# A longer, earlier-started pacing of the samples' recurrence in the projection stage

**Profiler page.** How to read it: one execution, slowest core, us unless ns; L and a number is a source line. 1 busy time by engine, 2 the same in 40 slices (tenths; PEclk the granted TensorE clock), 3 DMA queues, 4 the chain that set the end, 5 groups by cost and what they waited for, 6 DMA issues and landing times. The chain is left out here.

```text
span 1845.2 us, 38751 instructions
## 1 busy us (share of the span) xinstructions
PE 1700.8 (92%) x16137; PEld 1491.4 (81%) x16137; DVE 1100.8 (60%) x1943; ACT 569.3 (31%) x1218; POOL 374.0 (20%) x477
## 2 busy tenths in 40 slices
PE   4999899998999988999988998787999999999997
PEld 1998889887999988999884555565987999998776
DVE  3214677777676346889965654563775544443456
ACT  1335433432322222443426755133634100000000
POOL 0000920000001332222124770444000000000600
PEclk8999999999999989999998999798999999999999
DMA  7446785463546886566457560787771233234231
GB/s 270 136 131 196 177 261 170 137 183 104 180 151 208 286 278 219 185 195 212 150 137 278 212 185 1 244 282 239 219 212 66 87 92 92 81 92 141 80 111 63
DMA packets 241283, 311.11 MB, mean 169 GB/s; under 512 B 41557, under 2 KB 192493, under 8 KB 235222
## 3 DMA queue, kind: packets, MB, share of 16 engines
q1 hardware_dynamic: 211862, 176.72, 31.2%
q0 software_dynamic: 29248, 131.93, 21.9%
HBM read 281.19 MB, written 79.61 MB: 196 GB/s over the span
## 5 line engine op out<-in xcount | busy, mean ns | idle before, releaser
L307 PE MATMUL inp_acc<-hh,inp_wh 128*128 128x272 f32 (+1 forms) x1072 | 335.4, 313 | 17.7 <-DVE inp_wl L279 14.6
L307 PE MATMUL inp_acc<-hl,inp_wh 128*128 128x272 f32 (+1 forms) x1072 | 311.9, 291 | 0.0
L307 PE MATMUL inp_acc<-hh,inp_wl 128*128 128x272 f32 (+1 forms) x1072 | 311.7, 291 | 0.0
L307 PEld LDWEIGHTS inp_acc<-hh,inp_wh 128*128 128x128 f32 (+1 forms) x1072 | 203.3, 190 | 32.6 <-DVE inp_wl L279 15.2
L307 PEld LDWEIGHTS inp_acc<-hl,inp_wh 128*128 128x128 f32 (+1 forms) x1072 | 203.9, 190 | 3.4 <-issue 3.1
L307 PEld LDWEIGHTS inp_acc<-hh,inp_wl 128*128 128x128 f32 (+1 forms) x1072 | 203.2, 190 | 0.4
L274 DVE CAST trk_wh<-trk_w 128x1024 fp32r<-128x1024 f32 x62 | 46.2, 745 | 179.8 <-PE trk_pz L288 124.2
L1444 PE MATMUL cmp_pH<-cmp_RTh,cmp_w1h 128*128 128x256 f32 (+3 forms) x512 | 149.8, 293 | 0.0
L279 DVE TENSOR_TENSOR inp_wl<-inp_w,inp_wh 128x1024 fp32r<-128x1024 f32 x64 | 77.4, 1209 | 120.4 <-ACT inp_wh L461 119.2
L1444 PE MATMUL cmp_pH<-cmp_RTl,cmp_w1h 128*128 128x256 f32 (+3 forms) x512 | 147.0, 287 | 0.0
L1444 PE MATMUL cmp_pH<-cmp_RTh,cmp_w1l 128*128 128x256 f32 (+3 forms) x512 | 146.8, 287 | 0.0
(11 more groups left out here) (602 smaller groups left out, 3745.3 us busy)
## 6 DMA issues: line engine op xcount, KB each, us to landing
trk_w<-in_w_ffn_dram SPq DMA_DIRECT2D x66, 512.0 KB, 3.9
out_dram<-in_cache_dil_dram POOLq DMA_DIRECT2D x64, 511.0 KB, 5.8
inp_w<-in_w_in_dram SPq DMA_DIRECT2D x63, 512.0 KB, 7.1
sdi_kv<-in_cache_dil_dram SPq DMA_DIRECT2D x288, 64.0 KB
ringA<-in_w_ada_dram SPq DMA_DIRECT2D x16, 1024.0 KB, 8.1
PT<-inp_o SPq DMA_DIRECT2D x58, 272.0 KB, 4.5
ada_wada<-in_w_ada_dram SPq DMA_DIRECT2D x8, 1024.0 KB, 11.3
out_dram<-in_cache_dil_dram POOLq DMA_DIRECT2D x16, 508.0 KB, 8.4
```

Source lines behind the costliest of these rows:

```text
L307: i = pe.matmul(out, l, r, start=(first and n == 0), stop=(last and n == 2))
```

**Old kernel.**

| | us |
|---|---|
| median of 3 runs | 1854.48 |
| lowest and highest run | 1852.68, 1856.24 |
| span of the profiled execution | 1845.2 |
| TensorE busy in the span | 1700.8 (92%) |
| VectorE busy in the span | 1100.8 (60%) |
| ScalarE, GpSimd busy | 569.3 (31%), 374.0 (20%) |

**Task.**

```python
h = x * (1.0 + sc_m) + sh_m
q_a, kvc, kvs, kvw, g_a, p_b, q_c, k_c, v_c, g_mrg = _split(h @ lp['w_in'], IN_SPLITS)
...
def step(S, inp):                       # S: (B, 8 heads, 64, 64)
    r_t, d_t, k_t, v_t, kk_t, b_t = inp
    sa = jnp.einsum('bhij,bhj->bhi', S, -kk_t)
    S = S * d_t[:, :, None, :] + sa[..., None] * b_t[:, :, None, :] + v_t[..., None] * k_t[:, :, None, :]
    return S, jnp.einsum('bhij,bhj->bhi', S, r_t)
S1, out = lax.scan(step, S0.astype(jnp.float32), xs)
```

**Modification.** The position of the recurrence's first instruction goes from 8 to 6 units behind the prologue of 17 units, and the distance between half steps from 9.8 to 11.4 units. The first instruction is then at unit 23.0 in place of 25.0, and the last at 23 + 7.8 x 11.4 = 111.9 in place of 25 + 7.8 x 9.8 = 101.4. No instruction is added or taken away; only their order on VectorE changes.

```diff
--- before.py
+++ after.py
@@ -1312,7 +1312,7 @@
             @block.vector
             def _(dve):
                 weave(proj.vector(dve), mix.prepare_vector(dve), mix.chunk_vector(dve), mix.state_vector(dve), mix.norm_vector(dve),
-                      mix.sample.vector(dve, PROLOGUE + 8, 9.8), mix.early_vector(dve))
+                      mix.sample.vector(dve, PROLOGUE + 6, 11.4), mix.early_vector(dve))
 
             @block.gpsimd
             def _(pool):
```

**Predicted.** The prediction took the stage as bound by TensorE. A 4.8 us stop less 1 us given back made +3.8 us, with some re-ordering noise and a little lost speed: 1859 us, range 1850 to 1866.

**Effect.** The edit cost 1.7% of the run time.

| | before | after |
|---|---|---|
| median, us | 1853.58 (4 runs) | 1883.89 (4 runs) |
| lowest and highest, us | 1851.47, 1856.24 | 1882.62, 1886.00 |
| span of the profiled execution, us | 1845.2 | 1884.2 |
| TensorE busy, us | 1700.8 | 1708.7 |

The change makes the kernel slower: the ratio is 1.0172 with a 95% interval of 1.0148 to 1.0196, which is 27.4 to 36.3 us on 1853.58.

The account below looks back on a forecast made before the run.

Parts of the forecast that it names:

- costs nothing: End of the recurrence: last instruction moves from unit 101.4 to 111.9, still ahead of unit 122 where TensorE needs outputs; no cost.
- The stop at the load: Recurrence's start: VectorE stands from about 231.3 to 236.9 us; TensorE stops about 4.8 us, up to 5.8 if late.
- a little lost speed: Behind TensorE's stop at the recurrence's start: a small loss, named with re-ordering noise beside the +3.8 us, without its own size.
- The gain from wider spacing: Between 262 and 600 us: half steps farther apart give other VectorE work room, returning about 1 us of TensorE's waits.

**Why the prediction was wrong.**

The direction was right, slower, but the size was not: some 5 us were forecast, and the kernel went from 1853.58 to 1883.89 us, 30.3 us more. The larger part came from the recurrence's later end, by way of GpSimd, and the smaller from the stop at its start.

**The main cause of the outcome was left out.** The recurrence's last instruction moved from unit 101.4 to 111.9, and the prediction held that this costs nothing, since TensorE needs the outputs only at unit 122. That reading of TensorE was sound: the outputs were read back at 649.17 us and TensorE took them at 662.24 us. But it asked only who uses the outputs, and not who stands waiting for the recurrence's end. That is GpSimd, whose store comes at unit 107. Before, the recurrence ended at 594.2 us and the store went out at 604.18 us without a wait. After, GpSimd waited 16.73 us there, with the copies that shift the caches (line 569) behind it in its queue. Nine of them, some 0.5 MB each, then went out within 5.4 us; the DMA engines were busy to 0.97 and 1.00, a weight load landed 34.9 us after its issue, and TensorE stopped for 19.1 us and then worked at half the clock (0.50, 1.2 GHz) until 691 us. This is shown: in the kernel before, with VectorE untouched and only GpSimd made to wait 18.40 us ahead of that store, the time rose by 18.5 us to 1871.27 us, with a stop of 16.6 us on TensorE. The Trainium skill, in DMA: Bandwidth & Descriptors, Rules for kernel authors, says that spreading DMAs over SyncE, ScalarE and GpSimd gains no bandwidth, because all of them run on the same 16 DMA engines and interleave. The trace agrees in that both queues had shares of these engines: in the 70 us around the stop GpSimd's queue had 48.2% of the 16 engines and the queue of the weight loads 31.7%.

**The stop at the load was right in mechanism and too small in its cost.** With the first instruction moved ahead, the prediction had VectorE come to the recurrence's first instruction at about 231.3 us and stand until the loads landed at 236.9 us, and TensorE stop for 4.8 us, up to 5.8 us. VectorE stood from about 231.4 to 237.78 us (6.33 us idle), and TensorE stopped for 5.6 us. What it didn't price is the clock behind the stop: "a little lost speed" was a granted clock of 0.50 for the first 3 us in which TensorE worked again, and 0.64 in the next, where before it had 1.00: about 1.9 us. With the early start alone, at the old pace, the kernel took 1861.93 us, 9.4 us more than before, nearly twice the 4.8 us. The Trainium skill, in TensorE: Matmul & The Clock Gate, What's actually happening, has two states of the clock, 1.2 GHz for an idle array and 2.4 GHz for a busy one; the trace agrees in that the window from 680 to 685 us, inside the long stop, shows 0.50.

**The gain from wider spacing did not come.** The prediction gave back 1 us of TensorE's two largest waits for VectorE between 262 and 600 us, 5.4 and 2.5 us. They became 6.8 and 2.5 us.

**The sum.** The two costs, each measured alone, are 9.4 us (early start, old pace) and 18.5 us (GpSimd made to wait, VectorE as before), 27.9 us together, inside the measured interval of 27.4 to 36.3 us. So they account for the outcome within what was measured; the wider spacing by itself may add up to 3.4 us, from single traces. With the start as before and the wider spacing kept, the kernel took 1871.19 us, 18.7 us more than before, about what the wait on GpSimd cost alone. The spans differ by 39.0 us, but the trace of before has one fall of the clock less than the other traces; with only GpSimd made to wait, and VectorE's order as before, the kernel had that fall too and had lost 4.1 us by its end. Another 4.1 us come behind the projection, whose last matmul starts 34.9 us later. There the traces of the other kernels lie between 3.3 us ahead of that of before and 3.8 us behind it, so this part is within what single traces differ by.

**What stays open.** Letting three or five more copies go ahead of the store took 11.6 and 12.7 us of the loss away, and no more: six copies were still sent in one burst, and a weight load still landed late, 20.4 and 24.6 us after its issue. The store's own transfers had landed before that load was issued, so they don't hold it. Over all the kernels, the worst weight load between 600 and 700 us took 16.1 and 16.4 us with a burst of five copies, 20.4 to 24.6 us with six and 32.4 to 34.9 us with nine, so the copies are the likely cause of this rest too. It isn't shown by a run: a kernel whose copies don't stand behind the store at all was not tried. Nor does a burst of nine copies stop TensorE by itself: behind the one at 234.11 us in the kernel before, a weight load landed after 18.3 us and nothing waited, since ScalarE took it up only 27.2 us after its issue; the late load of the change was wanted after 12.3 us.

**What to carry to other kernels.**

When a piece of work is made to end later, look for every engine that waits for its end, and for what stands behind that wait in the same queue, not only for who uses the result. Here the transfers behind the wait had nothing to do with the work, and the engine that waited was busy for 20% of the span, yet their burst cost 18.5 us. When work is made to start sooner, compare the landing of its last load with the new place of its first instruction: an engine that takes instructions in order stops everything behind it, and here the price was the stop and the lower clock behind it.

**What the runs showed of the hardware.**

A DMA issue can itself be held up when transfers pile up: on SyncE's queue an issue that took 0.33 to 0.44 us in the 20 us before the burst took 5.16 and then 20.84 us, and no later weight load could be issued during that time. And the granted clock can differ between executions of the same work: at about 400 us the trace of before had 1.00 throughout, and in the kernel that differs from it only by a wait on GpSimd, some 200 us later, it fell to 0.50 there; between 389 and 500 us that trace lost 4.1 us.
